# All u blocks and dots in the front stage of a PEER layer, the third grid of gates kept on chip

### Which function is being tuned?

```python
def block(xb):
    q = (xb @ w_q).reshape(tb, PEER_HEADS, 2, PEER_DHALF)
    sc = jnp.einsum('thpd,hpnd->thpn', q, sub_keys, preferred_element_type=jnp.float32)
    top_s, top_i = lax.top_k(sc, PEER_TOPK)
    cand_s = top_s[:, :, 0, :, None] + top_s[:, :, 1, None, :]
    cand_id = top_i[:, :, 0, :, None] * PEER_NKEYS + top_i[:, :, 1, None, :]
    best_s, best_j = lax.top_k(cand_s.reshape(tb, PEER_HEADS, PEER_TOPK * PEER_TOPK), PEER_TOPK)
    ids = jnp.take_along_axis(cand_id.reshape(tb, PEER_HEADS, PEER_TOPK * PEER_TOPK), best_j, -1)
    gate = jax.nn.softmax(best_s, -1).reshape(tb, PEER_HEADS * PEER_TOPK)
    ids = ids.reshape(tb, PEER_HEADS * PEER_TOPK)
    hid = jnp.einsum('td,ted->te', xb, u_tab[ids], preferred_element_type=jnp.float32)
    act = (gate * jax.nn.gelu(hid, approximate=False)).astype(xb.dtype)
    return jnp.einsum('te,ted->td', act, v_tab[ids])
```

### Which lines change?

- All 128 u blocks run in the front stage, in order, and all 128 dots; the dots' ring of rows grows from 2 to 3. The experts stage has no u blocks and no dots. All 128 GELU outputs go to DRAM and come back (96 before).
- Two of the three grids are stored to DRAM (in 16 pieces each, 8 before); the third stays in the yard, and the experts stage reads it there. Gating is therefore two VectorE instructions a turn (256 and 128 columns) where it was one of 384.
- The rings of the experts stage lie in a spare area, shared with the one-hot operands, and in new tiles of the stage: 6 values (4 before), 12 gathered rows (8 before). Gathered v rows are fetched only from the start of that stage; 2 values and 2 activations are loaded ahead of it.
- Choices, grids, stores and dots are spread over 128 slots.
- GpSimd computes the remainders of the u blocks 4, 6, ... 16, VectorE those of the others. The choice works through its one-hot table in two halves.
- The copy of the last tokens' input is gone; the scaling by ALPHA moves to the start of the experts stage.

```diff
-EARLY = 96
-LATE = NKEYS - EARLY
-TURN = NKEYS // LATE
-DOTS_EARLY = 88
-DOT_GROUP = 4
-PIECES = 8
+KEPT = GRIDS - 1
+PIECES = 16
 PIECE = NKEYS // PIECES
...
+    POOL_FROM, POOL_TO = 4, 18
+
+    def on_pool(self, n):
+
+        return self.POOL_FROM <= n < self.POOL_TO and n % 2 == 0
...
+    def split_u_low_on_pool(self, pool, r):
+        pool.wait_ge(self.high_ready, r + 1)
+        at = r % self.RING
+        self.nc.gpsimd.tensor_tensor(self.rows(self.low[at][:]), self.rows(self.raw[at][:]), self.rows(self.high[at][:]).bitcast(F32),
+                                     ALU.subtract).then_inc(self.pool_u_low, 1)
...
 class DotRows:
...
-    RING = 2
+    RING = 3
...
 class MixRows:
...
-    RING = 8
...
+    RING = 12
...
 class Turns:
...
-    RING_V, RING_G, RING_E = 4, 4, 4
...
+    AHEAD, RING_V, RING_G, RING_E = 2, 6, 4, 4
...
-    GATES_FROM, GATES_OVER = (18, 44, 70), 16
-    CHOICES = ((1, 8), (8, 16), (33, 42), (59, 68))
+    GATES_FROM, GATES_OVER = (19, 57, 95), 21
+    CHOICES = ((1, 8), (8, 17), (40, 55), (78, 93))
...
-    store_from = [a + GATES_OVER for a in GATES_FROM]
-    dot_slots = Spread([(17, 34, 22), (44, 60, 22), (70, 86, 24), (86, 95, 20)])
...
+    store_from = [a + GATES_OVER for a in GATES_FROM[0:KEPT]]
+    dot_slots = Spread([(18, 40, 34), (42, 56, 4), (57, 78, 35), (80, 94, 4), (95, 116, 35), (116, 126, 16)])
+    WEIGHTS_AT = (112, 126)
...
-                for r in range(SETS + EARLY + blocks.RING):
+                for r in range(SETS + NKEYS):
                     blocks.load(sp, r)
 
+                sp.wait_ge(spread, GRIDS * BATCHES)
                 for b in range(2):
-                    sp.wait_ge(kept[b], 16 * (turns.RING_E // 2))
-                sp.wait_ge(turns.stored[1], 16 * GRIDS)
+                    sp.wait_ge(kept[b], 16)
                 for m in range(turns.RING_G):
                     turns.load_gates(sp, m)
+                for m in range(turns.AHEAD):
                     turns.load_early(sp, m)
-                for p in (2, 3):
-                    sp.wait_ge(turns.stored[p], 16 * GRIDS)
-                for m in range(turns.RING_V):
                     turns.load_values(sp, m)
...
-                for n in range(EARLY):
+                for n in range(NKEYS):
                     for i in batches.inside(n):
                         one_hots(i)
-                    if n:
+                    if n == 0:
+                        rank(SETS - 1)
+                    elif n + 2 < NKEYS and not blocks.on_pool(n + 2):
                         blocks.split_u_low(dve, SETS + n + 2)
...
             @block.gpsimd
             def _(pool):
-                for m in range(TURNS):
-                    i = DOTS_EARLY + dots.RING + m // 2
-                    if m % 2 == 0 and i < STEPS:
-                        dots.fetch(pool, i)
-                    if m + mixes.RING < STEPS:
-                        mixes.fetch(pool, m + mixes.RING)
+                for i in range(STEPS):
+                    mixes.fetch(pool, i)
...
-                for j in range(AHEAD):
-                    blocks.multiply(pe, FIRST + j, DENSE)
-                for m in range(TURNS):
-                    mix(m)
-                    j = m // TURN + AHEAD
-                    if m % TURN == TURN - 2 and j < LATE:
-                        blocks.multiply(pe, FIRST + j, DENSE)
...
-                    flat = turns.g[m % turns.RING_G].rearrange("p s a n -> p (s a n)")
-                    nc.vector.tensor_tensor(held(m), held(m), flat, ALU.mult).then_inc(turns.gated, 1)
+                    ge = turns.ge[m % turns.RING_E]
+                    nc.vector.tensor_tensor(ge[:, 0:KEPT * GRID], ge[:, 0:KEPT * GRID],
+                                            turns.g[m % turns.RING_G].rearrange("p s a n -> p (s a n)"), ALU.mult)
+                    nc.vector.tensor_tensor(ge[:, KEPT * GRID:], ge[:, KEPT * GRID:], grid[:, m, :], ALU.mult).then_inc(turns.gated, 1)
```

More of the change, by code:

```diff
@@ L1621, in __init__ @@
         self.top, self.topi = s.sb("top", [P, HEADS, TOPK]), s.sb("topi", [P, HEADS, TOPK], U32)
-        self.parts = [s.sb(f"part{i}", [P, HEADS * TOPK], U32) for i in range(4)]
+        self.parts = [s.sb(f"part{i}", [P, HEADS * TOPK], U32) for i in range(3)]
         self.digit = [s.sb(f"digit{i}", [P, HEADS * TOPK], BF16) for i in range(2)]
-        self.hot = s.sb("hot", [P, HEADS, TOPK * TOPK], BF16)
+        self.hot = s.sb("hot", [P, HEADS // 2, TOPK * TOPK], BF16)
         self.steps16 = s.sb("steps16", [P, TOPK], BF16)
@@ L1702, in choose @@
         place = topi.rearrange("p h k -> p (h k)")
[L1703 removed]
+        by16, by4, mid2 = (m[:, picked] for m in self.parts)
         first, second = (m[:, picked] for m in self.digit)
@@ L1713, in choose @@
         for side, digit in enumerate((first, second)):
-            link(v.tensor_tensor(hot3, digit.unsqueeze(2).broadcast_to(wide), self.steps16[:].unsqueeze(1).broadcast_to(wide), ALU.is_equal))
-            link(v.tensor_tensor(hot4, hot4, n4[:, :, side].unsqueeze(2).broadcast_to(each), ALU.mult))
+            for part in halves:
+                n = part.stop - part.start
+                each, wide, to = [P, n, TOPK, TOPK], [P, n * TOPK, TOPK], slice(part.start * TOPK, part.stop * TOPK)
+                hot4 = self.hot[:, 0:n].rearrange("p h (a b) -> p h a b", a=TOPK)
+                hot3 = self.hot[:, 0:n].rearrange("p h (k a) -> p (h k) a", a=TOPK)
+                link(v.tensor_tensor(hot3, digit[:, to].unsqueeze(2).broadcast_to(wide),
+                                     self.steps16[:].unsqueeze(1).broadcast_to(wide), ALU.is_equal))
+                link(v.tensor_tensor(hot4, hot4, n4[:, part, side].unsqueeze(2).broadcast_to(each), ALU.mult))
+                link(v.tensor_reduce(self.picks[:, 1 + side, picked][:, to], hot3, axis=AX.X, op=ALU.add))
+                yield
+        if len(halves) == 1:
             yield
-            link(v.tensor_reduce(self.picks[:, 1 + side, picked], hot3, axis=AX.X, op=ALU.add))
             yield
@@ L1961, with __init__ @@
 class MixRows:
-    RING = 8
-    def __init__(self, nc, s, rows, v_tab, ids, weight, acc):
-        self.nc, self.rows, self.v_tab, self.ids, self.weight, self.acc = nc, rows, v_tab, ids, weight, acc
+    RING = 12
+    def __init__(self, nc, s, v_tab, ids, weight, acc):
+        self.nc, self.v_tab, self.ids, self.weight, self.acc = nc, v_tab, ids, weight, acc
+        self.rows = [s.sb(f"v_rows{i}", [P, D]) for i in range(self.RING)]
         self.fetched = [s.sem(f"v_fetched{i}") for i in range(self.RING)]
@@ L1981, in mix, with __init__ @@
             dve.wait_ge(self.used, i)
-        self.nc.vector.scalar_tensor_tensor(self.acc, self.rows[i % self.RING], self.weight[:, i:i + 1], self.acc,
+        self.nc.vector.scalar_tensor_tensor(self.acc, self.rows[i % self.RING][:], self.weight[:, i:i + 1], self.acc,
                                             ALU.mult, ALU.add).then_inc(self.used, 1)
 class Turns:
-    RING_V, RING_G, RING_E = 4, 4, 4
-    def __init__(self, nc, s, v, g, ge, v_tab, gates, early):
-        self.nc, self.v, self.g, self.ge, self.gates, self.early = nc, v, g, ge, gates, early
+    AHEAD, RING_V, RING_G, RING_E = 2, 6, 4, 4
+    def __init__(self, nc, s, spare, v_tab, gates, early):
+        self.nc, self.gates, self.early = nc, gates, early
         self.v_v = v_tab.rearrange("(b p) d -> b p d", p=P)
+        cut = lambda at, n, width: [spare[:, at + i * width:at + (i + 1) * width] for i in range(n)]
+        self.v = cut(0, self.AHEAD, D)
+        self.ge = cut(self.AHEAD * D, self.AHEAD, DENSE)
+        self.g = [ap.rearrange("p (s a n) -> p s a n", s=KEPT, a=1) for ap in cut(self.AHEAD * (D + DENSE), self.RING_G, KEPT * GRID)]
         self.load_v = [s.sem(f"load_v{i}") for i in range(self.RING_V)]
@@ L1999, in __init__, with widen @@
         self.stored = [s.sem(f"stored{i}") for i in range(PIECES)]
+    SPARE = AHEAD * (D + DENSE) + RING_G * KEPT * GRID
+    def widen(self, s):
+        self.v += [s.sb(f"v{i}", [P, D])[:] for i in range(self.AHEAD, self.RING_V)]
+        self.ge += [s.sb(f"ge{i}", [P, DENSE])[:] for i in range(self.AHEAD, self.RING_E)]
     def load_gates(self, sp, m):
@@ L2013, in load_values, with load_early, peer_front @@
         sp.dma_start(self.v[m % self.RING_V], self.v_v[m]).then_inc(self.load_v[m % self.RING_V], 16)
[L2015 to L2022, removed]
+    def load_early(self, sp, m):
+        if m >= self.RING_E:
+            sp.wait_ge(self.act_low, m - self.RING_E + 1)
+        sp.dma_start(self.ge[m % self.RING_E], self.early[m]).then_inc(self.load_e[m % self.RING_E], 16)
+def peer_front(nc, c, name, h, w_q, keysT_in, u_tab, uT_tab, turns, yard, spare, ids, gate, weight, gates, early):
     ORDER = (TT - 1,) + tuple(range(DENSE_TILES))
@@ L2043, in peer_front @@
     with Stage(nc, name) as s:
+        hTh, hTl = s.sb("hTh", [P, KC, SEQ], F32R), s.sb("hTl", [P, KC, SEQ], F32R)
```

(91 more changed lines are left out.)

126 lines of the change are left out of this document (36 added, 90 removed).

### What does the profiler show before the change?

One profiled execution on the slowest core, in us unless ns is written; L12 is line 12 of the kernel. 1 busy time (PEld: TensorE's weight loads), 2 busy tenths in 40 slices (PEclk: granted clock), 3 DMA queues, 4 the chain that ended last, 5 costly groups with the idle time before them and its releaser, 6 DMA issues. The chain is left out here.

```text
span 2425.7 us, 29755 instructions; the slowest of 8 cores (2409.0 to 2425.7 us)
## 1 busy us (share of the span) xinstructions
PE 2087.1 (86%) x10899; PEld 1774.4 (73%) x10899; DVE 1532.0 (63%) x3201; ACT 811.1 (33%) x1483; POOL 537.2 (22%) x412
## 2 busy tenths in 40 slices
PE   6998788877999998989853999999999994986775
PEld 5886588867888998989853887877788883465332
DVE  3541755544689887878633777777777764336854
ACT  2224233332223655747511333323333323310000
POOL 2431100022410211202222222222234201002450
PEclk9999899989999999999976999999999997975898
DMA  4330000012325788797887999999999947128996
GB/s 123 88 97 8 2 1 1 1 60 71 97 80 176 238 250 278 241 309 231 256 282 248 317 319 319 324 317 321 318 314 314 310 153 235 55 90 275 331 336 238
DMA packets 221440, 486.53 MB, mean 201 GB/s; under 512 B 18000, under 2 KB 140336, under 8 KB 209776
## 3 DMA queue, kind: packets, MB, share of 16 engines
q1 hardware_dynamic: 157648, 237.66, 31.4%
q0 software_dynamic: 46224, 201.87, 25.6%
q10 hardware_dynamic: 17424, 45.10, 5.5%
HBM read 438.17 MB, written 46.40 MB: 200 GB/s over the span
## 5 line engine op out<-in xcount | busy, mean ns | idle before, releaser
L1931 PE MATMUL p0h_block_ps<-p0h_hTh,p0h_block_h 128*128 128x384 f32 (+1 forms) x1152 | 408.8, 355 | 96.7 <-PEq L73 38.7
L1931 PE MATMUL p0h_block_ps<-p0h_hTl,p0h_block_h 128*128 128x384 f32 (+1 forms) x1152 | 400.2, 347 | 0.0
L1931 PE MATMUL p0h_block_ps<-p0h_hTh,p0h_block_l 128*128 128x384 f32 (+1 forms) x1152 | 399.6, 347 | 0.0
L1951 POOL DMA_INDIRECT p0h_u_rows<-in_u_dram,p0h_ids x128 | 135.7, 1060 | 797.4 <-DVE p0h_u_rows L1958 729.0
L1931 PEld LDWEIGHTS p0h_block_ps<-p0h_hTh,p0h_block_h 128*128 128x128 f32 x1152 | 222.8, 193 | 109.5 <-issue 61.6
L2400 DVE TENSOR_TENSOR p0e_vl<-p0h_yard,p0e_vh 128x1024 fp32r<-128x1024 f32 x128 | 156.6, 1223 | 159.1 <-ACT p0e_vh L2346 158.9
L2327 PE MATMUL p0e_ops<-p0e_vh,p0e_acth 128*128 128x512 f32 x768 | 240.0, 394 | 19.2 <-DVE p0e_actl L2396 18.9
L1909 ACT CAST p0h_block_h<-p0h_block 128x1024 fp32r<-128x1024 f32 x144 | 151.3, 1051 | 292.2 <-DMA p0h_block<-in_uT_dram 161.5
L2327 PE MATMUL p0e_ops<-p0e_vl,p0e_acth 128*128 128x512 f32 x768 | 237.6, 391 | 0.0
L2327 PE MATMUL p0e_ops<-p0e_vh,p0e_actl 128*128 128x512 f32 x768 | 237.6, 391 | 0.0
L2346 ACT CAST p0e_vh<-p0h_yard 128x1024 fp32r<-128x1024 f32 x128 | 134.4, 1050 | 287.9 <-DMA p0h_yard<-in_v_dram 159.8
(11 more groups left out here) (503 smaller groups left out, 3652.2 us busy)
## 6 DMA issues: line engine op xcount, KB each, us to landing
p0h_block<-in_uT_dram SPq DMA_DIRECT2D x128, 512.0 KB, 5.4
p0h_yard<-in_v_dram SPq DMA_DIRECT2D x128, 512.0 KB, 14.9
gates<-p0h_yard ACTq DMA_DIRECT2D x24, 1024.0 KB, 8.9
p0h_yard<-gates SPq DMA_DIRECT2D x128, 192.0 KB, 14.5
early<-p0f_gel ACTq DMA_DIRECT2D x96, 192.0 KB, 4.6
p0h_yard<-early SPq DMA_DIRECT2D x96, 192.0 KB, 14.2
gdnp_raw<-in_a_w_in_dram SPq DMA_DIRECT2D x16, 1024.0 KB, 6.4
p0h_block<-in_peer_w_q_dram SPq DMA_DIRECT2D x16, 512.0 KB, 4.3
```

The costliest lines, as they stand in the source:

```text
L1931: last = self.nc.tensor.matmul(self.bank[r % 2][:, 0:cols], w[:, k, :], x[:, k, 0:cols], start=(k == 0 and m == 0), stop=(k == KC - 1 and ...
L1951: self.nc.gpsimd.indirect_dma_start(self.rows[i % self.RING][:], None, self.u_tab, bass.IndirectOffsetOnAxis(ap=self.ids[:, i:i + 1], axis ...
```

### How long did it take before?

| | |
|---|---|
| time, median of 3 (lowest, highest) | 2432.47 us (2428.41, 2521.56) |
| the profiled execution | 2427.49 us; span 2425.7 us on its slowest core |
| TensorE, VectorE, ScalarE, GpSimd busy | 86%, 63%, 33%, 22% of the span |
| DMA | 486.53 MB, mean 201 GB/s |
| dense u matmuls of the PEER layer | from 608.0 to 1962.4 us |
| dense v matmuls | from 1322.2 to 1999.4 us |

### What did the forecast say?

TensorE was taken to pace the front until 1200 us, and DMA the experts stage, narrowly; 1370 + 25 + 550 = 1945 us against 2003 before, 58 us less, so 2372 us expected, range 2335 to 2412.

### Faster or slower?

New time over old: 0.9741, so faster.

The changed kernel took 2368.93 us, median of four (2364.51 to 2408.33); the kernel before, 2477.01 us (2428.41 to 2563.82). Both medians contain executions in which one die ran at a lower clock; without those the ratio is 0.9741, with a 95% interval of 0.9692 to 0.979, so the change is 2.6% faster. The profiled execution took 2364.51 us, span 2362.9 us on core 6; before, 2427.49 us and 2425.7 us on core 5.

The account below looks back on a forecast made before the run.

Parts of the forecast that it names:

- The forecast sum for the end of the experts stage: Front stage end 1370, border 25 and experts stage 550 give 1945 us, against 2003 before, 58 us less.
- The step that failed: Experts stage: 176 MB in all at 320 GB/s, 550 us, against 681 us at 301 GB/s before.
- The steady rate: Experts stage: DMA at 320 GB/s, 4.3 us a turn.
- VectorE (3.75 us a turn) and TensorE (4.04) lie under DMA (4.3): Experts stage, per turn: VectorE 3.75 us, TensorE about 4.0, DMA 4.3; all close together, DMA last.
- The stage border: Between front and experts stages: TensorE's standstill becomes about 25 us instead of 38.
- The front stage: Front stage: 39 u blocks left at 1200 us, at 4.17 us each, 163 us; end near 1370 us.
- the allowance for DMA: Front's last blocks: 1.6 dots each ask about 1.5 MB per 4.17 us, over what DMA moved; some 10 us.
- the strongest way to the other side: Front's dots hold blocks at 5 us from 95 on, experts stays at 4.7 us a turn; ends near 2450 us.
- its premise: Whole kernel, the case near 2450 us: DMA is simply shared by both stages and total traffic hardly falls.
- the crawl of the front's last blocks: Front, 1200 to 1280 us before: seven blocks, DMA 87% busy with two dots per block and the third grid's 8 MB store.
- GpSimd's remainders of seven u blocks: Front, blocks 4 to 17: small effect, as VectorE was the limit there only for a few microseconds.

### Why the time came out as forecast, and which terms did not

The main cause is the traffic of the third grid, 16.8 MB that no longer move, in stretches where DMA sets the pace. With u blocks and dots left in the front stage but this grid stored to DRAM and read back, the kernel took 2437 to 2451 us beside 2381 us for the changed kernel and 2444 us or more for the kernel before: the gain of 63 us was gone, to within a few microseconds. The traces put 31 us of it at the end of the front stage and 33 us into the experts stage, 4.67 against 4.45 us a turn for 1.442 against 1.376 MB. Without this part, the move of 32 u blocks and 40 dots gave nothing that these runs resolve: with it, but with the grid stored, the v matmuls began at 1404 us instead of 1322 (on a slower chip) and took 613 us instead of 678. It also has a price in bytes, 12.6 MB of GELU outputs that are now stored and read back.

Point by point:

- The forecast was 2372 us against 2432 (a ratio of 0.975); measured 2368.93 us, and a ratio of 0.9741. The forecast sum for the end of the experts stage, 1945 us, stands against 1942. So near a hit was luck: the front stage was priced 12 us too dear, the border 18 us too dear and the experts stage 24 us too cheap.
- The step that failed is the experts stage, priced at 550 us: 176 MB at 320 GB/s or 4.3 us a turn, from its first turn to its last. It took 574 us between first and last matmul, and 581 us on another chip, because DMA's mean rate over the stage was 304 GB/s. No row behind the forecast showed 320 GB/s; the one for the same stage before had 301, and 176 MB at 301 GB/s would have been 585 us. The steady rate was right: 1658 matmuls from 1500 to 1900 us are 4.34 us a turn, at 317 GB/s and a DMA share of 0.98. What was missing is the start and the end. The first 135 us ran at 477 matmuls, 5.09 us a turn, about 20 us lost, although DMA moved 315 GB/s there; in the last 39 us DMA was done with most of its work (139 GB/s, a share of 0.41), and TensorE finished at its own pace.
- The bytes say where the 20 us went: 135 us at 315 GB/s are 42.5 MB, and the 26.5 turns done in them use 36.5 MB. The other 6 MB lay in the rings ahead of their use, and 6 MB at 315 GB/s are an estimated 19 us; the ring of twelve gathered rows alone holds 6.3 MB. In the first 38 us after 1362 us 16 fetches of gathered rows were issued and their software queue held 59.6% of DMA's time, while five of the seven v blocks issued then took a median of 19.0 us to land and the other two 29.7 us (13.8 us over the whole stage). Fewer bytes alone don't cure it: with half of the gathered rows left out, the steady turn fell to 4.07 us, TensorE's own pace, but the first 135 us still held only 512 matmuls, 19 us lost against that pace. No run changed the ring alone, so that a smaller ring would win these microseconds is not shown.
- That VectorE (3.75 us a turn) and TensorE (4.04) lie under DMA (4.3) in the steady part was right to a few hundredths: VectorE's rows after sum to 3.75, and with half of the gathered rows left out ScalarE's waits for v loads gave way to waits for TensorE, at 4.07 us a turn.
- The stage border was priced at 25 us instead of 38; it is 7. The forecast took the idle TensorE for something that every border has. The trace before divides it: TensorE's last u matmul of the front stage ends at 1273.7 us, the last dot at 1288, GpSimd then still issues eight fetches of v rows until 1299.7, and the next stage starts at 1312. With these fetches moved behind the border in the kernel before, it shrank by 12.5 us. What fills the 12 us between GpSimd's last issue and the next stage (8 us with the fetches moved) is not shown. After the change GpSimd has no such fetches ahead of the border, its last dot fetch ends 15 us before TensorE's last matmul, and the last dot ends 5 us before it.
- The front stage was priced to end at 1370 us; it ended at 1358. The forecast had 39 u blocks left at 1200 us, at 4.17 us each, 163 us, and added 10 us for DMA-heavy last blocks and took off 5. In the trace after only 31 were left (97 GELUs had begun), but also 224 of the third grid's small matmuls, 28 us: 31 x 4.17 + 28 = 157 us of TensorE's work in 158 us. So the work left was sized about right with other parts, and the allowance for DMA was not needed: TensorE was never idle from 1200 to 1320 us, and then for 5 us.
- What the forecast named as the strongest way to the other side, 5 us a block from 95 on and 4.7 us a turn, near 2450 us, did not come, though its premise did: total traffic fell by 4.2 MB only. The last 31 blocks did take 5.1 us each, but with the third grid's matmuls among them and TensorE busy; and the experts stage's share of the traffic fell from about 205 to 176 MB, which gave 4.34 us a turn.
- The forecast blamed the crawl of the front's last blocks before (171 matmuls in 80 us) on the third grid's store and two dots a block. The store is a part of it: with the store's bytes written at the start of the front stage, the kernel before got back 14 us of front stage, but writing them early delayed the first u block by 24 us, and the kernel was no faster (ratio 1.0042). Its last blocks still took 7.6 us each at a DMA share of 0.69. By its waits (73 us of GpSimd for a dot to free a row buffer, 51 us of VectorE for a row) it was two row buffers for two dots a block that held it; no run gave that kernel a third, so this is argued and not shown. The change removes both, with three buffers and at most 1.7 dots a block.
- GpSimd's remainders of seven u blocks were called small. With VectorE doing them all the ratio was 0.9771 (0.9741 to 0.9801), beside 0.9743 (0.9712 to 0.9775) with them on GpSimd: some 7 us, not resolved. One remainder takes GpSimd 2.41 us and VectorE 1.22. The Trainium skill, "GPSIMD Engine Reference", section "Engine selection", has two-input elementwise work about twice as slow on GpSimd; the trace agrees. Nor does VectorE get back all that it hands over: beside GpSimd's remainders four of its operations of the choices took 8.2 us, and 4.9 us with GpSimd's share left out.

In the steady rows of the experts stage DMA moved 307 to 317 GB/s a core at a share of 0.97 to 0.99, with all eight cores streaming. The Trainium skill, "DMA: Bandwidth & Descriptors", section "Specifications", gives about 358 GB/s as the HBM limit of a core. The measurement stays 11% below it or more; an estimate by the page's figure would have put the stage at 176 MB / 358 GB/s = 492 us, under the 521 us of TensorE's pace, and would have named the wrong engine.

Open: the grid kept on chip in the kernel before, with nothing else moved, was not run; there the yard also holds the loads' rings, and on-chip memory would have to be laid out anew. So what keeping the grid is worth is shown only with the u blocks and dots in the front stage.

### What carries over to other kernels?

When a stage is near TensorE's pace and DMA's at the same time, price a change in bytes over the rate of the steady rows, and look for the bytes that never had to leave the chip; here, moving work between two such stages gave nothing that could be resolved. Price a stage's start and end apart from its steady turns: what fills the rings ahead of use comes on top. Read a border's idle time from the engine that finishes last, GpSimd's issues included. Time taken out of a border by issuing loads later can be lost again, if DMA is the limit of the next stage.

### What did the runs show of the hardware?

- The third grid cost about what its bytes cost at the steady rate: 8.4 MB at 310 GB/s are an estimated 27 us, and 31 us (written) and 33 us (read) were measured, in a trace whose execution was 14 us above the fastest of its kernel.
- VectorE's operations slowed down while GpSimd computed remainders beside them: one of the choices' (128x1024, bf16) took 2046 ns on average instead of 1222, a u remainder (fp32) 1417 instead of 1225.
- After a stretch of idling TensorE's granted clock fell, and the first matmuls then took longer: after the 38.7 us gap in the kernel before, u matmuls took 0.52 us each for about 3 us, and 0.33 after (rows below). In the gap the granted clock reads 0.50 (first row of the second fence, third figure from the end), the lower of its two levels (1.2 GHz). Short waits at a stage's start cost a second time in this way: the changed kernel's first 135 us in the experts stage were granted 0.91, its steady part 0.99.

Two u matmuls of the kernel before, 0.5 and 3.8 us after the gap (start us, us):

```profile
1312.80 0.52 PE L1931 MATMUL p0h_block_ps<-p0h_hTl,p0h_block_h 128*128 128x384 f32 x1
...
1316.11 0.33 PE L1931 MATMUL p0h_block_ps<-p0h_hTh,p0h_block_h 128*128 128x384 f32 x1
```

The kernel before, 20 us inside the gap and the first 20 us of full work behind it:

```profile
1280.00:1300.00 20.00, 0.00 (x0) 0.00 (x0) 3.77 (x6) 0.65 (x2) 10.11 (x10) 0.50 0.96 322
...
1320.00:1340.00 20.00, 20.00 (x99) 17.64 (x98) 15.99 (x21) 7.85 (x11) 5.77 (x6) 1.00 0.67 210
```
